# Expert rounds: the last gated product is turned one unit later, and the expert weights come as one block per unit

**Profiler page.** One profiled execution on the slowest core, in us unless ns is written; L12 is line 12 of the kernel. 1 busy time (PEld: TensorE's weight loads), 2 busy tenths in 40 slices (PEclk: granted clock), 3 DMA queues, 4 the chain that ended last, 5 costly groups with the idle time before them and its releaser, 6 DMA issues.

```text
span 1481.9 us, 21510 instructions
## 1 busy us (share of the span) xinstructions
PE 1430.1 (97%) x7602; PEld 1226.6 (83%) x7602; DVE 1173.9 (79%) x1395; ACT 1013.2 (68%) x1260; POOL 26.9 (2%) x29
## 2 busy tenths in 40 slices
PE   9999999978988999999999999999999999999995
PEld 8889999977978788788788888878888888888884
DVE  7866665485635789888888888888888889888895
ACT  6866664345535677777777777777777777777773
POOL 0000000000000000000000000000000000001000
PEclk9999999998978999999999999999999999999998
DMA  9435556453221899999999999999999999999990
GB/s 277 143 111 173 170 171 225 161 174 117 73 86 56 306 368 373 369 375 375 351 382 377 347 370 380 378 357 369 376 352 377 381 347 384 377 363 365 394 369 31
DMA packets 211960, 427.17 MB, mean 288 GB/s; under 512 B 8000, under 2 KB 63808, under 8 KB 211904
## 3 DMA queue, kind: packets, MB, share of 16 engines
q1 hardware_dynamic: 208848, 415.88, 77.9%
q0 software_dynamic: 2912, 10.49, 1.8%
q10 hardware_dynamic: 144, 0.06, 0.0%
HBM read 420.63 MB, written 5.77 MB: 288 GB/s over the span
## 4 chain that ended last, share of the span: by engine, by line
PE 89%; DVE 4%; ACT 4%; issue 2%; DMA 1%; DVEq 0%; ACTq 0%; POOL 0%; POOLq 0%
PE bank L780 21%; PE bank L782 21%; PE bank L781 21%; PE bank L412 6%; PE bank L413 6%; PE bank L414 6%; PE bank L718 2%; PE bank L474 1%; PE bank L514 1%; ACT m_hi L653 1%; DVE m_lo L659 1%; PE bank L1968 1%; DMA raw<-in_rnn_w_in 1%; ACT w_hi L457 1%; DVE normed L536 0%
## 5 line engine op out<-in xcount | busy, mean ns | idle before, releaser
L659 DVE TENSOR_TENSOR m_lo<-m_raw,m_hi 128x1024 fp32r<-128x1024 f32 x672 | 790.2, 1220 | 108.0 <-ACT m_hi L653 107.6
L653 ACT ACTIVATE m_hi<-m_raw 128x1024 fp32r<-128x1024 f32 x672 | 674.2, 1053 | 230.1 <-PE bank L782 230.1
L780 PE MATMUL bank<-m_hi,xe_hi 128*128 128x512 f32 x896 | 358.3, 400 | 2.1 <-issue 2.1
L782 PE MATMUL bank<-m_hi,xe_lo 128*128 128x512 f32 x896 | 354.1, 395 | 0.0
L781 PE MATMUL bank<-m_lo,xe_hi 128*128 128x512 f32 x896 | 353.9, 395 | 0.0
L780 PEld LDWEIGHTS bank<-m_hi,xe_hi 128*128 128x128 f32 x896 | 169.3, 189 | 39.8 <-issue 2.2
L782 PEld LDWEIGHTS bank<-m_hi,xe_lo 128*128 128x128 f32 x896 | 169.0, 189 | 39.7
L781 PEld LDWEIGHTS bank<-m_lo,xe_hi 128*128 128x128 f32 x896 | 169.3, 189 | 37.8
L780 PE MATMUL bank<-m_hi,gt_hi 128*128 128x512 f32 x448 | 178.1, 397 | 1.0 <-DVE gt_lo L848 1.0
L782 PE MATMUL bank<-m_hi,gt_lo 128*128 128x512 f32 x448 | 177.1, 395 | 0.0
L781 PE MATMUL bank<-m_lo,gt_hi 128*128 128x512 f32 x448 | 176.8, 395 | 0.0
(11 more groups left out here) (269 smaller groups left out, 1403.3 us busy)
## 6 DMA issues: line engine op xcount, KB each, us to landing
m_raw<-in_moe_w SPq DMA_DIRECT2D x336, 1024.0 KB, 6.2
raw<-in_ffn_w SPq DMA_DIRECT2D x22, 1024.0 KB, 5.1
raw<-in_ffn_w SPq DMA_DIRECT2D x8, 1408.0 KB, 6.1
raw<-in_rnn_w_in SPq DMA_DIRECT2D x7, 1024.0 KB, 9.3
raw<-in_attn_w_out SPq DMA_DIRECT2D x4, 1024.0 KB, 5.1
y_rows<-y_rows POOLq DMA_DIRECT2D x7, 512.0 KB, 6.3
raw<-in_rnn_w_out SPq DMA_DIRECT2D x3, 1024.0 KB, 5.2
raw<-in_q_w_up SPq DMA_DIRECT2D x4, 576.0 KB, 5.4
```

The source lines that it names most:

```text
L653: act.activation(m_hi[:, u % SPLIT, cols], m_raw[:, u % RAW, cols], ACT.Copy).then_inc(S("m_hi_ready"), 1)
L659: dve.tensor_tensor(m_lo[:, u % SPLIT, cols], m_raw[:, u % RAW, cols], m_hi[:, u % SPLIT, cols].bitcast(F32), ALU.subtract).then_inc(S("m_ ...
L780: pe.matmul(o, xh, wh, start=first, stop=False)
L782: return pe.matmul(o, xl, wh, start=False, stop=last)
```

**Old kernel.**

- time, median of three runs: 1485.34 us (1483.59 to 1485.56)
- profiled execution, its own time: 1483.73 us
- profiled execution, its span: 1481.9 us
- TensorE busy: 1430.1 us, 97% of the span
- VectorE busy: 1173.9 us, 79%
- ScalarE busy: 1013.2 us, 68%
- TensorE's waits for the gated product (L718): 4.1 us, 7 times, longest 0.6 us
- expert weight loads (m_raw): 336 of 1024.0 KB, 6.2 us median from issue to landing
- packets of all DMA: 211,960; 8,000 under 512 B, 63,808 under 2 KB, 211,904 under 8 KB

**Task.**

```python
def swiglu(h, w1, w3, w2):
    return (jax.nn.silu(h @ w1) * (h @ w3)) @ w2

def moe_swiglu(h, w_router, w1, w3, w2):
    logits = (h @ w_router).astype(jnp.float32)
    top_v, top_i = lax.top_k(logits, TOP_K)                 # TOP_K = 2
    gates = jax.nn.softmax(top_v, axis=-1)
    dense_gate = jnp.sum(jax.nn.one_hot(top_i, N_EXPERTS, dtype=jnp.float32) * gates[..., None], axis=-2)
    out = jnp.zeros(h.shape, jnp.float32)
    for e in range(N_EXPERTS):                              # N_EXPERTS = 8
        y = swiglu(h, w1[e], w3[e], w2[e]).astype(jnp.float32)
        out = out + dense_gate[..., e:e + 1] * y
    return out.astype(h.dtype)
# w1, w3: (8, 1024, 3584), w2: (8, 3584, 1024), float32
```

**Modification.** The host lays the expert weights out as one array, with the 8 KB of a partition in a row for each unit. A load is then 128 rows of 8 KB in place of 512 of 2 KB (w1, w3) or 256 of 4 KB (w2). In rounds with a follower, the turn of the last gated product and its two copies go from unit 38 to unit 39, where the last round has them already.

```diff
+def units_of_experts(w1, w3, w2):
+    by = {"w1": np.asarray(w1)[0], "w3": np.asarray(w3)[0], "w2": np.asarray(w2)[0]}
+    out = np.empty((N_EXPERTS, UNITS, P, UNIT), np.float32)
+    for u, (kind, c, half) in enumerate(ORDER):
+        if kind == "w2":
+            r0 = (4 * c + 2 * half) * P
+            piece = by[kind][:, r0:r0 + 2 * P, :].reshape(N_EXPERTS, 2, P, D)
+        else:
+            r0 = 4 * half * P
+            piece = by[kind][:, r0:r0 + 4 * P, c * STEP:(c + 1) * STEP].reshape(N_EXPERTS, 4, P, STEP)
+        out[:, u] = piece.transpose(0, 2, 1, 3).reshape(N_EXPERTS, P, UNIT)
+    return out
...
         def moe_load(sp, expert, u):
-            kind, c, half = ORDER[u]
-            if kind == "w2":
-                src = w2_v[bass.ds(expert, 1), :, 4 * c + 2 * half:4 * c + 2 * half + 2, :]
-                dst = m_raw[:, u % RAW, :].rearrange("p (k n) -> p k n", k=2)
-            else:
-                v = w1_v if kind == "w1" else w3_v
-                src = v[bass.ds(expert, 1), :, 4 * half:4 * half + 4, c * STEP:(c + 1) * STEP]
-                dst = m_raw[:, u % RAW, :].rearrange("p (k n) -> p k n", k=4)
-            sp.dma_start(dst, src.rearrange("a p k n -> (a p) k n")).then_inc(S(f"m_landed{u % RAW}"), 16)
+            src = expert_units[bass.ds(expert, 1), u, :, :]
+            sp.dma_start(m_raw[:, u % RAW, :], src.rearrange("a p n -> (a p) n")).then_inc(S(f"m_landed{u % RAW}"), 16)
...
         AFTER_W3 = UNITS - 4
+        LAST_TURN = UNITS - 3
...
                 if following and u == AFTER_W3:
                     turn_rows(pe, m + 1)
+                if following and u == LAST_TURN:
                     pe.wait_ge(S("gt_ready"), m * STEPS + LAST)
                     transpose_step(pe, m, LAST)
...
                 if following and u == AFTER_W3:
                     xe_hi_copy(act, m + 1)
-                if u == (AFTER_W3 if following else UNITS - 3):
+                if u == LAST_TURN:
                     gt_hi_copy(act, m, LAST)
...
-                if u == (AFTER_W3 if following else UNITS - 3):
+                if u == LAST_TURN:
                     gt_lo_copy(dve, m, LAST)
```

More of the change, by code:

```diff
@@ L97 @@
 RUNS = N_EXPERTS * PASSES
+ORDER = []
+for _c in range(STEPS):
+    ORDER += [("w1", _c, 0), ("w1", _c, 1), ("w3", _c, 0), ("w3", _c, 1)]
+    if _c:
+        ORDER += [("w2", _c - 1, 0), ("w2", _c - 1, 1)]
+ORDER += [("w2", STEPS - 1, 0), ("w2", STEPS - 1, 1)]
+assert len(ORDER) == UNITS and UNITS % RAW == 0 and UNITS % SPLIT == 0
+def units_of_experts(w1, w3, w2):
[10 more added lines that the diff above has]
+    return out
 def shape_constants():
@@ L142, in trunk @@
 def trunk(nc, norm_final, norm_ffn, rnn_w_in, rnn_w_a, rnn_w_i, rnn_w_out, kv_w_down, kv_w_up, q_w_down, q_w_up,
-          attn_w_out, ffn_w1, ffn_w3, ffn_w2, moe_router, moe_w1, moe_w3, moe_w2, consts, tokens, vectors, out):
+          attn_w_out, ffn_w1, ffn_w3, ffn_w2, moe_router, expert_units, consts, tokens, vectors, out):
     ctx = ExitStack()
@@ L2021 @@
 _INS = ["norm_final", "norm_ffn", "rnn_w_in", "rnn_w_a", "rnn_w_i", "rnn_w_out", "kv_w_down", "kv_w_up", "q_w_down", "q_w_up",
-        "attn_w_out", "ffn_w1", "ffn_w3", "ffn_w2", "moe_router", "moe_w1", "moe_w3", "moe_w2"]
+        "attn_w_out", "ffn_w1", "ffn_w3", "ffn_w2", "moe_router"]
 def tokens_by_feature(x, meta_tokens):
@@ L2049 @@
         args.append(nc.dram_tensor(f"in_{name}", a.shape, mybir.dt.from_np(a.dtype), kind="ExternalInput").ap())
+    arrays["expert_units"] = units_of_experts(inputs["moe_w1"], inputs["moe_w3"], inputs["moe_w2"])
+    args.append(nc.dram_tensor("expert_units", (N_EXPERTS, UNITS, P, UNIT), F32, kind="ExternalInput").ap())
     arrays["consts"] = shape_constants()
```

**Forecast.** TensorE was taken to set the pace of the expert rounds. Gain and new wait together made a round 0.5 us longer, times seven 3.5 us: forecast 1488.5 us, 0.2% slower, range 1483.5 to 1491.5.

**After the run.** The kernel needs nearly the same time, 0.20% more.

| | before | after |
|---|---|---|
| time, median of 20 runs each | 1484.40 us (1479.14 to 1486.26) | 1487.68 us (1485.04 to 1489.30) |
| ratio | | 1.0020, 95% interval 1.0013 to 1.0027 |
| span of the profiled run | 1481.9 us | 1484.4 us |

What follows compares the result with a forecast made beforehand.

Steps and rivals of the forecast that it cites:

- That TensorE sets the pace: Expert rounds, some 965 us of the span: TensorE is busy for 119.4 us in a stretch of 120 us.
- What goes: Ahead of unit 38: TensorE's 0.57 us wait for the gated product goes; unit 38 1.2 us earlier, net gain 0.8 us a round.
- the way to faster: Copies of gt sooner than in the eighth round, or one-block loads relieving something: 0.8 us a round kept, 1480 us; chance 0.13.
- What comes: Ahead of unit 40: a wait for the gt copies, 0.97 us idle in the eighth round; unit 40 at 725.5 against 725.16.
- The layout: Weight loads: no TensorE wait is for a load, matmul pace is the same with idle queues; larger packets should give nothing.

**Why the prediction was right.**

**The cause of the 0.2%.** With the turn of the last gated product moved one unit later (from ahead of unit 38 to ahead of unit 39), TensorE no longer waits 0.57 us a round for the gated product, but waits 0.99 us a round for gt_lo, since ScalarE and VectorE do the last unit's m_hi and m_lo ahead of the two copies gt_hi and gt_lo. Unit 40 starts 0.41 us later, and its first matmul takes 0.09 us longer to the next one, so the round is 0.50 us longer, 3.5 us in seven rounds; the kernel measured 1.0020 times the time before (1.0013 to 1.0027). With the turn and its copies moved alone, without the new layout, it took 1486.42 us against 1484.63 us (1.0016, 1.0007 to 1.0025), with the same 7.9 us of waits. With the turn moved and the copies put ahead of m_hi and m_lo, it took 1479.43 us (0.9964, 0.9951 to 0.9976), and the waits in the seven rounds were gone.

**That TensorE sets the pace.** The prediction took this from 119.4 us of busy time in 120 us. It held. The waits of TensorE's matmuls in the expert rounds were 6.7 us in total before and 9.5 us after: 2.8 us more, and the time rose by 3.0 us. With the turn moved and the copies put ahead they were 2.6 us: 4.1 us less, and the time fell by 5.3 us (3.6 to 7.3). There TensorE was busy for 120.00 of 120 us.

**What goes.** The prediction counted 1.2 us less ahead of unit 38, 0.4 us of it taken again by the turn one unit later, which leaves a gain of 0.8 us a round. The trace after has unit 38 at 0.79 us behind the transposes of the next expert's rows in place of 1.99, and 0.35 us for the turn (720.18 to 720.53). The gain was real: with the turn moved and the copies put ahead of m_hi and m_lo, six rounds took 4.0 us less than before. That is 0.67 us in each, so the 0.8 us was too much by 0.13. Unit 39 started 0.84 us sooner than before and unit 40 0.76 us sooner, as the turn makes one more slow first matmul (0.31 us to the next one in place of 0.23). Over some eight units more the lead fell to 0.67 us without a wait of TensorE; why is not shown. The prediction also named the way to faster: the copies made sooner than in the eighth round, the 0.8 us kept, 1480 us. With the turn moved and the copies put ahead the kernel measured 1479.43 us: 5.3 us less by the ratio (3.6 to 7.3), where seven times 0.67 us are 4.7.

**What comes.** The prediction read the price of the new wait from the one round that already worked this way, the eighth: unit 40 starts 4.01 us behind unit 39. In the edited rounds it was 4.04 us (720.53 to 724.57). The prediction set unit 40 at 725.5 against 725.16 before; shifted to the same start of the row transposes, the trace after has 725.57. The net of 0.5 us a round is what six rounds measured, 3.0 us in all. That the order of each engine's work is kept is what turns the copy's place in the program into a wait. On ScalarE the last transpose had ended at 720.78, and gt_hi still began only as m_hi was ending, at 722.29. On VectorE gt_hi was ready at 722.87, and gt_lo began only as m_lo was ending, at 723.75. The Trainium skill, "TensorE: Matmul & The Clock Gate", section "Architectural detail: the array is 16× 32×32, not 1× 128×128", states this of both engines: "ACT/DVE are strict FIFO". The trace agrees with it, by those times.

**The layout.** The prediction gave it nothing, because no wait of TensorE was for a load and the pace was the same with idle queues. It held. With the layout alone the kernel took 1483.36 us against 1484.63 us (0.9994, 0.9985 to 1.0003), and six rounds took 734.9 us where they took 734.8 before. A gain of up to 0.15% is not excluded by that interval. The work of the queues did get less: in the stretch from 640 to 1475 us the load queue's packets took this share of the 16 engines' time, before and with the layout alone:

```profile
q1 hardware_dynamic: 121575, 289.24, 94.3%
```

```profile
q1 hardware_dynamic: 39759, 289.48, 90.2%
```

The same bytes in a third of the packets took 4% less queue time, and no gain shows, as the buffers were never late. ScalarE reads them first, and ahead of m_hi it waited for TensorE to give an m_hi buffer back, never for a load; so it was before, from 500 to 1482 us (total us, times, longest):

```profile
ACT m_hi L653 <- PE bank L782: 223.7, 314, 1.4
```

In the same stretch from 640 to 1475 us a load landed in 5.9 us before and 5.7 us with the layout alone (medians), with seven buffers of 2.9 us each. The Trainium skill, "DMA: Bandwidth & Descriptors", section "Why small descriptors are slow (HBM only)", gives a fixed overhead of about 3 cycles a packet beside one cycle per 32 bytes; an estimate from that page is 4.7% for 2 KB, 2.3% for 4 KB and 1.2% for 8 KB, so 2.6% less queue time for this mix (two thirds of the bytes in 2 KB, one third in 4 KB before). The trace agrees in the direction and shows more than that: 4.1 points of 94.3, or 4.3%.

**The size.** The prediction had unit 40 0.34 us later (725.5 against 725.16) and 0.1 us for a slow first matmul, 0.44 us a round. It wrote 0.5, so its 3.5 us for seven rounds is rounded up; unrounded it is 3.1 us, and the forecast of 1488.5 us, 3.2 us over the 1485.34 us of the first three runs, stands near that. The traces have 0.41 and 0.09, so 0.50 us a round and 3.5 us in seven. By the ratio the time rose by 3.0 us (1.9 to 4.0), which holds all of these, so the times do not choose between them. Whether the kernel is slower by more or by less than 0.2% stays open as well: the ratio of 1.0020 lies on that bound, and the prediction gave 0.50 to one side and 0.37 to the other.

**What to carry to other kernels.**

A wait moves with the work that ends it. Before a step is put later on one engine, follow its result through the queues of the others: here the transposes were free to wait, but their copies stood behind 2.0 us of ScalarE's and 2.4 us of VectorE's work that was needed later than they were. Look for a place in the same trace that already works the new way, since one round of it gave the new distance to 0.03 us (4.01 us, and 4.04 in the edited rounds). And before a transfer is made better, look for an engine that waits for it: here none did, and a third of the packets for the same bytes brought nothing that the runs could show, with the queues at a share of 1.00.

**What the runs showed of the hardware.**

A DMA share of 1.00 in the stretch from 640 to 760 us, as the kernel before has it, did not limit the kernel. The layout alone brought the share to 0.96 there, and the rounds stayed as long. With the turn moved and the copies put ahead of m_hi and m_lo, on the new layout, the rounds became shorter at 372 GB/s in that stretch and a share of 0.96. Whether they would on the old layout is not shown, though the kernel before moved 372 GB/s too in the stretch from 520 to 640 us. From 640 to 1475 us the load queue's share was 94.3% and 95.1% in the two traces with rows of 2 and 4 KB, and 90.1% to 90.3% in the three with rows of 8 KB. The median landing was 5.9 and 5.5 us with the first, 4.9, 5.7 and 6.0 us with the second, so no clear difference.

TensorE's matmuls of 512 columns started every 0.23 us in every kernel, with packets of 4 KB and 2 KB or of 8 KB, and with no load under way at all; the first one after a break had its successor 0.31 to 0.34 us later.
